# A hybrid attention and SwiGLU layer on eight cores: how many parts each w_gu block is loaded in

## The diff under test

Every w_gu block is loaded in `PG` = 4 transfers of 512 KB (two k tiles each), each with its own semaphore. The host lays the weights out to match (`in_parts`), and `PIECES` makes piece q of a block wait for part q. Number, order and sizes of the other loads stay.

```diff
+PT = 2
+PG = KC // PT
+
 PARTS = [1] * N_CHUNKS
 for _chunk, _parts in (*((("mod", i), MOD_BLOCKS) for i in range(2 * PAIRS)), *((("gate", j), MOD_BLOCKS) for j in range(len(GATES))),
-                       (("gu", 0), 4), (("gu", 1), 2), (("gu", FG - 2), 2), (("gu", FG - 1), 2)):
+                       *((("gu", n), PG) for n in range(FG))):
     PARTS[AT[_chunk]] = _parts
 for _n, (_, _, _tiles) in enumerate(WD_CHUNKS):
     PARTS[AT["wd", _n]] = len(_tiles)
-
-PT = 2
-PG = KC // PT
```

## The program it belongs to

```python
h2 = rmsnorm(x, g_norm2[l]) * (1.0 + sc2) + sh2
gate, up = jnp.split(h2 @ w_gu[l], 2, axis=-1)      # w_gu: 1024 x 5632
x = x + g2 * ((jax.nn.silu(gate) * up) @ w_down[l]) # w_down: 2816 x 1024
...
return rmsnorm(x, g_final)
```

## Where the time went without the edit

| | before |
|---|---|
| median of three runs | 252.8 us (252.56 to 253.09) |
| the profiled execution, its own time | 253.22 us |
| its span, slowest core (core 1) | 251.4 us (cores 246.7 to 251.4) |
| granted clock, mean of core 1 / core 6 | 0.842 / 0.929 |
| PE, DVE, ACT busy | 83%, 70%, 48% of the span |
| HBM read | 74.54 MB, 299 GB/s over the span |
| issue to landing, w_gu in 2048 / 1024 / 512 KB | 30.8 / 20.1 / 17.4 us |

### Its profile

One profiled execution on the slowest core, in us unless ns is written; L12 is line 12 of the kernel. 1 busy time (PEld: TensorE's weight loads), 2 busy tenths in 40 slices (PEclk: granted clock), 3 DMA queues, 4 the chain that ended last, 5 costly groups with the idle time before them and its releaser, 6 DMA issues.

```text
span 251.4 us, 2813 instructions; the slowest of 8 cores (246.7 to 251.4 us)
## 1 busy us (share of the span) xinstructions
PE 209.1 (83%) x952; PEld 165.8 (66%) x952; DVE 175.7 (70%) x304; ACT 119.7 (48%) x192; POOL 7.9 (3%) x13
## 2 busy tenths in 40 slices
PE   5059999789889889935769993999699999999960
PEld 1059689779887744513458882787588888888830
DVE  0079904436294799979986752999499997979932
ACT  2472340247732010138197624771587757866611
POOL 2000020000000000000000000000000000003300
PEclk9999999999998888875667887688778888888995
DMA  5999999999999999999999999999999999996002
GB/s 123 297 328 320 312 336 351 325 326 334 321 329 338 318 329 330 336 336 322 315 355 317 334 337 328 347 340 334 334 344 331 342 325 327 336 328 204 0 0 85
DMA packets 14466, 75.24 MB, mean 299 GB/s; under 512 B 1746, under 2 KB 1778, under 8 KB 11764
## 3 DMA queue, kind: packets, MB, share of 16 engines
q1 hardware_dynamic: 14256, 74.77, 90.1%
q10 hardware_dynamic: 196, 0.30, 0.4%
HBM read 74.54 MB, written 0.52 MB: 299 GB/s over the span
## 4 chain that ended last, share of the span: by engine, by line
PE 44%; DMA 23%; DVE 17%; ACT 8%; issue 2%; DVEq 2%; ACTq 1%; SPq 1%
PE ps L975 20%; DMA ring<-w_gu 12%; PE ps L981 10%; DMA ring<-w_mod 8%; DVE ring L587 5%; PE ps L898 5%; DMA x<-xs 3%; PE ps L842 2%; DVE ring L605 2%; DVE wlo L738 2%; ACT whi L486 2%; PE ps L838 1%; ACT s L408 1%; DVE top L637 1%; PE ps L914 1%
## 5 line engine op out<-in xcount | busy, mean ns | idle before, releaser
L738 DVE TENSOR_TENSOR wlo<-ring,whi 128x1024 fp32r<-128x1024 f32 (+1 forms) x66 | 78.0, 1227 | 18.4 <-ACT whi L486 15.4
L486 ACT ACTIVATE whi<-ring 128x1024 fp32r<-128x1024 f32 (+1 forms) x66 | 65.3, 1040 | 33.9 <-DMA ring<-w_gu 26.7
L975 PE MATMUL ps<-whi,h 128*128 128x512 f32 x176 | 57.8, 469 | 13.1 <-ACT whi L486 10.2
L975 PEld LDWEIGHTS ps<-whi,h 128*128 128x128 f32 x176 | 40.1, 235 | 23.6 <-DVE h L731 8.2
L587 DVE SCALAR_TENSOR_TENSOR ring<-ring,condb 128x1024 f32<-128x1024 f32 x32 | 37.5, 1220 | 9.7 <-DMA ring<-w_mod 9.6
L981 PE MATMUL ps<-wlo,h 128*128 128x512 f32 x88 | 30.2, 452 | 0.0
L975 PE MATMUL ps<-whi,act 128*128 128x512 f32 x84 | 25.3, 426 | 0.0
L898 PEld LDWEIGHTS ps<-hT,ring 128*128 128x128 f32 x192 | 23.2, 201 | 2.6 <-DVE conv L665 1.6
L898 PE MATMUL ps<-hT,ring 128*128 128x130 f32 (+1 forms) x192 | 23.7, 287 | 1.3 <-DVE conv L665 1.3
L981 PEld LDWEIGHTS ps<-wlo,h 128*128 128x128 f32 x88 | 20.0, 228 | 4.7 <-DVE wlo L738 0.5
L975 PEld LDWEIGHTS ps<-whi,act 128*128 128x128 f32 x84 | 17.6, 212 | 3.5
(11 more groups left out here) (125 smaller groups left out, 220.4 us busy)
## 6 DMA issues: line engine op xcount, KB each, us to landing
ring<-w_mod SPq DMA_DIRECT2D x32, 512.0 KB, 16.6
ring<-w_gu SPq DMA_DIRECT2D x7, 2048.0 KB, 30.8
ring<-w_down SPq DMA_DIRECT2D x20, 512.0 KB, 18.1
ring<-w_gate SPq DMA_DIRECT2D x16, 512.0 KB, 25.3
ring<-w_conv SPq DMA_DIRECT2D x3, 2048.0 KB, 30.5
ring<-w_gu SPq DMA_DIRECT2D x6, 1024.0 KB, 20.1
ring<-w_out SPq DMA_DIRECT2D x2, 2048.0 KB, 26.4
ring<-w_q SPq DMA_DIRECT2D x1, 2048.0 KB, 27.0
```

What stands on the lines that cost most here:

```text
L486: a.activation(whi[:, p % HIGHS, 0:tiles, :].rearrange("p k n -> p (k n)"), slot(chunk)[:, first * HALF:(first + tiles) * HALF], ACT.Copy) ...
L738: v.tensor_tensor(wlo[:, p % LOWS, 0:tiles, :].rearrange("p k n -> p (k n)"), slot(chunk)[:, first * HALF:(first + tiles) * HALF], whi[:, ...
L975: pe.matmul(ps[:, bank, :], lhs[:, m, first_tile + q, :], whi[:, p % HIGHS, q, :], start=start and q == 0 and m == 0, stop=False)
```

## Measured

New time over old: 0.9904, so faster.

| | before | after |
|---|---|---|
| median of six runs | 252.79 us (252.24 to 253.71) | 250.15 us (249.38 to 250.85) |
| ratio after / before | | 0.9904, 95% interval 0.9878 to 0.993 |
| the profiled execution, its own time | 253.22 us | 249.99 us |
| its span, slowest core | 251.4 us (core 1) | 248.2 us (core 4) |
| TensorE busy in 145 to 180 us, that core | 28.91 of 35 us | 33.34 of 35 us |

The change makes the kernel faster by 2.64 us by the medians, to 250.15 us; 249.5 us was forecast.

The account below looks back on a forecast made before the run. Weight traffic and TensorE were taken to bound the last third on core 1, the end set by TensorE's last unbroken run. Sum: -4.7 + 1.0 + 0.4 = -3.3 us, so 249.5 us, 247.6 to 252.2 in 8 of 10 cases.

Parts of the forecast that it names:

- Where the end is set: Last third, core 1: the end follows when TensorE starts its last unbroken run, about 180 us, and its rate.
- Blocks 2 to 6 in parts: w_gu blocks 2 to 6: their waits also shrink, but this gives nothing, since the transfers pace them.
- block 7 carries the whole gain: First w_gu block after the second gate chunk: TensorE's run waits for it whole; later blocks come from a backlog; up to 4.7 us.
- The head start, 4.7 us less 1.0 us for VectorE: At block 7: first two tiles converted 4.7 us earlier; 1.0 us taken back for arrival pace and VectorE's four gate dots.
- Slower small transfers, 0.4 us: w_gu loads: 512 KB transfers may run at 330 to 332 GB/s against 337; 0.4 us counted, at most 0.6.
- The forecast way to slower: Last 61 us: busier TensorE granted clock 0.75, not about 0.80, costs 4.1 us, ending at 253.6; slower by over 0.2%: 0.09.

## Afterwards

### Why the prediction was right, and where a step of it failed

**The main cause.** The gain comes from two of the eleven w_gu blocks arriving in quarters: blocks 7 and 8 (counted from 0), the first two behind the second gate chunk. TensorE had run out of work while the gate chunk passed, and in the kernel before ScalarE sat idle 8.19 us until all of block 7 was there. Loading all blocks but block 7 in quarters gave nothing (ratio 1.0028, interval 0.9977 to 1.008), and block 7 alone in quarters hardly anything (0.9986, interval 0.9952 to 1.002). Loading only blocks 7 and 8 in quarters gave the whole gain (0.9915, interval 0.9876 to 0.9953, where the full change gave 0.9963 on the same chip and 0.9904 in the first measurement).

**Where the end is set, and the direction: right.** The prediction said that TensorE works gapless from 180 us on, so that the end follows the start of that run. By the trace of the kernel before, TensorE was busy for all of the 13 us from 228 to 241 us too, while the DMA share there was 0.17. After the change the first quarter of block 7 was taken up at 172.82 us and the last at 178.81, and the kernel went from 252.79 to 250.15 us. Blocks 2 to 6 in parts were said to give nothing, and no gain from them shows: blocks 7 and 8 alone did as well as all.

**The step that failed: block 7 carries the whole gain, because "the blocks after it are worked off from a backlog".** With block 7 alone in quarters the kernel took 252.27 us against 252.66 before and 249.90 with the full change on the same chip. The backlog was too thin for that. In the kernel before, ScalarE had already waited 1.13 us for block 8, which was complete at 185.04 us, and TensorE took it up at 188.32, only 3.3 us later. With block 7 alone in quarters, ScalarE took up its last quarter at 176.82 us and then sat idle 4.93 us until block 8 was complete at 183.85; TensorE ran dry again and waited 2.68 us, until 185.05. It then had to follow the conversions of a fresh block, and its second pair of low products came at 191.28 us, where in the kernel before, in another execution, it came at 192.00. So little of the head start was left. The prediction's sum came out near the mark because the change splits block 8 as well, which it counted on when it let quarters arrive one after the other behind block 7, but did not name as needed. With blocks 9 and 10 in halves already, 7 and 8 were enough.

**The head start, 4.7 us less 1.0 us for VectorE: the net was right, the parts were not.** The prediction let a quarter land every 1.56 us, so the first could be converted 4.7 us sooner. ScalarE took up the first quarter 6.17 us before the time of the whole block before (172.82 against 178.99), and the others 1.52, 2.44 and 2.03 us after one another. TensorE was 3.65 us earlier at block 9 (193.87 us, where the same products before stood at 197.52), close to the 3.7 forecast, because VectorE holds it after the change: VectorE reached the end of the gate dots 3.57 us earlier on the slowest core. The 3.57 us is the three pieces it no longer had left when the last quarter came, at about 1.13 us each, and 0.17 us of an earlier landing. So a larger start and a larger amount given back made nearly the forecast net, which is in part luck. That VectorE holds TensorE there is read from the chain of the first profile, not isolated: with the last four gate dots cut to a sixteenth of their columns the changed kernel was 0.35 us faster (interval -0.41 to 1.13) on a chip where the w_down transfers ended last on its slowest core. How much the dots cost where the clock is low stays open.

**Slower small transfers, 0.4 us: not seen.** The forecast's own bound was added up wrongly: 2% of seven blocks of 6.2 us is 0.9 us, not 0.6, though 0.4 lies within either. The last quarter of block 7 was taken up 0.18 us sooner than the whole block had been, and over the span the kernel read 302 GB/s from HBM after and 299 before. By stretches of the slowest core the rate was 329 GB/s against 337 before from 145 to 180 us, 343 against 332 from 180 to 210 and 311 against 330 from 210 to 228, so no steady loss shows. The Trainium skill, "DMA: Bandwidth & Descriptors", section "Bandwidth", advises batching DMAs to 1 MiB or more. By that the 512 KB parts should have cost rate. In this kernel, with transfers queued ahead at a DMA share of 0.99 to 1.01, quartering them cost none that can be seen.

**A term that was missing: the clock at the end.** TensorE's chain was 3.65 us earlier at block 9, but 3.22 us earlier at its last matmul. Between them lies TensorE work alone. In both kernels four matmuls took 1.05 us until about 233.5 us and 0.91 to 0.92 us from about 235 us on, at a granted clock of 0.81 and then 1.00. The rise came at nearly the same time, not at the same matmul, so the changed kernel had less of its work at the higher clock and lost 0.4 us of its lead.

**The forecast way to slower did not come.** The steadier TensorE was granted 0.81 in the stretches from 145 to 228 us, no less than the 0.78 to 0.81 before. That is between the two levels, 1.2 and 2.4 GHz (0.50 and 1.00). The Trainium skill, "TensorE: Matmul & The Clock Gate", section "Seeing it yourself", tells of a limiter that takes a whole die to 13/16 of the clock (0.81) once three of its cores run dense matmuls. The figure agrees with the 0.81 here. The whole die does not: from 210 to 228 us cores 0 and 1 were granted 0.81 and cores 2 and 3 of the same die 1.00, with TensorE busy for at least 17.29 of 18 us on all four. What decides which cores are held at 0.81 no run isolates.

**Why 2.64 us and not 3.3 us.** The 3.65 us at block 9 less 0.43 (clock) is 3.22 us, which is also what the two spans differ by (251.4 and 248.2 us). What is left to 2.64 us lies within the spread of the runs: the interval of the ratio, 0.9878 to 0.993, is 3.1 to 1.8 us. Three measurements gave 0.9904, 0.9963 and 0.9869. In the one of 0.9963 the chain of the changed kernel ended on w_down until 228.70 us with the cores at clock 1.00 in the stretch before it, so an earlier TensorE could be worth less there. Its twelve runs also fall into six that average 246.68 us, 1.57 us under the kernel before, and six of 248.3 to 249.3 us in which some cores took 246 us or more. Neither was tested as the reason.

### What to carry to other kernels

Splitting a load helps at the place where the consumer has run dry, here right behind a chunk that it does not use, and it must go on into the following block as well, or the wait only moves there. How many blocks need it is read from the wait that comes next; here two were enough. Look for the load on which the chain waits last, and ask what the next one will look like once the first is early. The Trainium skill, "Perfetto Trace Analysis", section "DMA Optimizations", names splitting for the case of DMA engines that are generally idle; here they were busy with a share of 0.99 to 1.01 from 145 to 228 us and splitting still gained 2.64 us. It moved the last bytes of block 7 hardly sooner (178.81 us against 178.99), but let the work on the first ones begin at 172.82 us.

### What the runs showed of the hardware that was not expected

The cores of one execution of the changed kernel differ by 6 us at the same work and the same order, and the granted clock goes with it. From 210 to 228 us core 4 (span 248.2 us) was granted 0.81 and did 70 matmuls; core 2 (span 242.9 us) was granted 1.00:

```profile
210.00:228.00 18.00, 17.29 (x75) 13.34 (x73) 15.22 (x14) 11.68 (x11) 2.21 (x1) 1.00 0.95 317
```

Core 2's TensorE has gaps there (17.29 of 18 us) and still does more matmuls (75 against 70). On the four cores at 1.00 (2, 3, 6 and 7) the chain's last wait for a transfer is one for w_down; on core 4 it is block 7.

The time of the kernel is that of its slowest core, and this hides what happens on the others. On the chip where the three kernels ran side by side, the cores of all runs with a mean granted clock below 0.87 average 249.8 us before, 249.0 with block 7 alone in quarters and 247.1 with the full change; those at 0.87 or more average 246.1, 243.6 and 243.3 us. So the full change gains 2.8 us on either kind of core, but block 7 alone gives 2.5 us of it where the clock is high and 0.8 us where it is low, and the low ones set the kernel's time. The groups are formed by the clock that was granted, which was not under control.

Unexplained is that quarters for blocks 7 and 8 alone did better than quarters for all on the one chip where both ran, by 1.56 us in the runs that the ratios use (interval 0.39 to 2.69, six and twelve runs). Over all runs it is 0.77 us and its interval includes zero; by the median core of the faster die it is 1.20 us (interval 0.65 to 1.78).
